# Expert stage in plain fp32 on column groups of 32 partitions, with 96 slots per expert, block transposes on VectorE and a ring of twelve weight slots

**Trace summary.** The page is one execution under the profiler, slowest core; times in us unless marked ns, Lnnn a source line. Parts: engine busy times, 40 slices in busy tenths (PEclk is TensorE's granted clock), DMA queues, the critical chain, the costliest instruction groups (busy, mean ns, idle before and its releaser), DMA issues.

```text
span 1112.7 us, 14261 instructions
## 1 busy us (share of the span) xinstructions
PE 936.2 (84%) x5274; PEld 766.6 (69%) x5274; DVE 788.0 (71%) x780; ACT 614.1 (55%) x709; POOL 280.5 (25%) x241
## 2 busy tenths in 40 slices
PE   5799888499839999999999329994899999999970
PEld 2699844397637888888887115883688888888850
DVE  0698787743647989898987181246679989898946
ACT  1543355412426887878786031133477878878731
POOL 3267432300410212212122330003311222212014
PEclk9899978789869999999999759995899999999995
DMA  9956288640886999999999992022889999999905
GB/s 368 307 202 238 85 303 315 238 170 2 347 350 230 361 388 384 377 381 373 372 369 364 303 355 114 1 77 97 296 299 381 369 374 374 375 381 373 384 34 189
DMA packets 82239, 314.25 MB, mean 282 GB/s; under 512 B 16243, under 2 KB 35035, under 8 KB 57488
## 3 DMA queue, kind: packets, MB, share of 16 engines
q1 hardware_dynamic: 59840, 272.12, 65.4%
q0 software_dynamic: 17184, 39.35, 9.6%
q10 hardware_dynamic: 5168, 2.15, 0.7%
HBM read 308.48 MB, written 25.32 MB: 300 GB/s over the span
## 4 chain that ended last, share of the span: by engine, by line
PE 76%; DVE 8%; DMA 7%; ACT 4%; issue 3%; POOL 1%; ACTq 1%; SPq 0%; POOLq 0%; DVEq 0%
PE ps L618 70%; PE ps L915 2%; DMA xs<-h,di 2%; PE ps L932 1%; DMA raw<-in_w_in_even 1%; DMA raw<-in_w_mod 1%; DMA gb<-ysl,di 1%; DMA ysl<-yrow,gtab 1%; DVE y L1794 1%; DMA par<-modd 1%; PE ps L676 1%; ACT H L1124 1%; ACTq L1108 0%; DVE rt L1374 0%; DVE gb L1791 0%
## 5 line engine op out<-in xcount | busy, mean ns | idle before, releaser
L1482 DVE TENSOR_TENSOR L<-raw,H 128x2048 fp32r<-128x2048 f32 x144 | 329.9, 2292 | 70.0 <-ACT H L1124 66.6
L618 PE MATMUL ps<-H,hTh 128*128 128x512 f32 (+1 forms) x912 | 330.6, 362 | 6.5 <-DVE hTl L1733 4.1
L1124 ACT ACTIVATE H<-raw 128x2048 fp32r<-128x2048 f32 x144 | 276.3, 1919 | 94.0 <-PE ps L618 86.8
L618 PE MATMUL ps<-L,hTh 128*128 128x512 f32 (+1 forms) x912 | 324.3, 356 | 0.0
L618 PE MATMUL ps<-H,hTl 128*128 128x512 f32 (+1 forms) x912 | 324.1, 355 | 0.0
L618 PEld LDWEIGHTS ps<-H,hTh 128*128 128x128 f32 x912 | 176.7, 194 | 31.2 <-issue 5.3
L618 PEld LDWEIGHTS ps<-L,hTh 128*128 128x128 f32 x912 | 175.8, 193 | 23.2
L618 PEld LDWEIGHTS ps<-H,hTl 128*128 128x128 f32 x912 | 176.3, 193 | 21.5
L570 POOL DMA_INDIRECT ysl<-yrow,gtab x32 | 43.7, 1367 | 437.6 <-ACT yrow L1321 409.9
L1482 DVE TENSOR_TENSOR Lx<-raw,Hx 128x2048 fp32r<-128x2048 f32 x48 | 109.9, 2289 | 9.0 <-ACT Hx L1124 9.0
L1124 ACT ACTIVATE Hx<-raw 128x2048 fp32r<-128x2048 f32 x48 | 92.1, 1919 | 36.0 <-PE ps L618 34.9
(11 more groups left out here) (249 smaller groups left out, 1170.0 us busy)
## 6 DMA issues: line engine op xcount, KB each, us to landing
raw<-in_w_gate_exp SPq DMA_DIRECT2D x64, 1024.0 KB, 7.1
raw<-in_w_up_exp SPq DMA_DIRECT2D x64, 1024.0 KB, 7.2
raw<-in_w_down_exp SPq DMA_DIRECT2D x64, 1024.0 KB, 8.2
raw<-in_w_mod SPq DMA_DIRECT2D x48, 1024.0 KB, 8.3
raw<-in_w_in_even SPq DMA_DIRECT2D x10, 1024.0 KB, 14.2
par<-modd POOLq DMA_DIRECT2D x10, 1024.0 KB, 8.7
raw<-in_w_out_even SPq DMA_DIRECT2D x4, 1024.0 KB, 10.4
raw<-in_w_fnet SPq DMA_DIRECT2D x4, 1024.0 KB, 17.8
```

The source lines that it names most:

```text
L618: return nc.tensor.matmul(out, a, b, start=start, stop=stop)
L1124: nc.scalar.activation(hi_lo(n, 1)[0][:, 0, :], raw[:, r % RAW, :], ACT.Copy).then_inc(s_hi, 1)
L1482: nc.vector.tensor_tensor(b[:, 0, :], raw[:, ring(base + n) % RAW, :], a[:, 0, :].bitcast(f32), ALU.subtract).then_inc(s_lo, 1)
```

**Old kernel.**

| | us |
|---|---|
| median of 3 runs | 1113.73 (1108.72 to 1120.33) |
| the profiled execution | 1114.68 |
| span of its trace | 1112.7 |
| mean granted TensorE clock | 0.914 of full |
| TensorE busy | 936.2 (84%) |
| VectorE busy | 788.0 (71%) |
| ScalarE busy | 614.1 (55%) |
| GpSimd busy | 280.5 (25%) |
| DMA | 314.25 MB, mean 282 GB/s |

**Reference program.**

```python
g_p, g_idx = lax.top_k(softmax(x @ w_rg + b_rg), 1)        # best of 4 groups
e_p, e_idx = lax.top_k(softmax(e_sel), 2)                  # best 2 of its 4 experts
weights = g_p * e_p / sum(e_p)
hid = silu(x @ w_gate[e]) * (x @ w_up[e])                  # 1024 -> 512
out = sum over the two experts of weights * (hid @ w_down[e])   # 512 -> 1024
```

**Change tried.**

- The experts' matmuls become plain fp32, without splits, `H`, `L`, `Hx` and `Lx`. An expert has 96 slots (`CAP`) in three groups of 32 (`GROUPS`). For each group s and each of 8 (4 for down) chunks of the contraction, four matmuls j with 32 stationary columns and 256 moving columns write to partitions 32j to 32j+31: for gate and up 128 columns of each, for down 256 columns. That is 96 + 48 matmuls for an expert.
- A group's slots lie four times over the partitions: partition p holds slot 32s + p % 32, and p // 32 says which quarter of the row. So a 1 KB quarter row is gathered and scattered on its own, with indices in a new table `stab`; an expert takes three gathers and three scatters of 128 indices.
- `xg` and `hid` are turned by VectorE's 32 x 32 block transposes (`x_transposed`, and in `hidden`) in place of TensorE's transposes, the copies and the splits.
- The weights run through `wring`, 12 slots of 1 MB, which lies over `raw`, `H` and `L`. The six slots of `raw` can be loaded as before, the six others once the projection that uses `H` and `L` is done (`s_unit`). A slot is free when TensorE has used it (`s_pair`, `s_dn`).
- `x_picked` makes 96 columns in place of 128, `y_rows` is one copy in place of two, and all three blocks of `h` are made by VectorE (three L1721 in place of one, no L1284, no L552).
- TensorE's order within `expert(e)`: gate and up of e (`into_hidden`, two halves), then down of e-1 (`out_of_hidden`, two halves). The loop stays six turns of two experts.
- The overflow path runs above 96 tokens, in up to three passes.

```diff
+CAP = 96
+GROUPS = 3
+RING = 2 * RAW
...
+        wring = place("wring", RING * UNIT, f32, [RING, UNIT], over=16512)
...
+            def load_expert(l, e, at, u, i=None):
+                m = transfer(at, u)
+                if m >= RING:
+                    done, n = expert_freed(l, m - RING)
+                    sp.wait_ge(done, n if i is None else i * 4 + n)
+                elif m < RAW:
+                    sp.wait_ge(*freed(spot(STREAM[l] + m) - RAW))
+                else:
+                    sp.wait_ge(s_unit, (WF, END)[l])
+                sp.dma_start(wring[:, m % RING, :], expert_src(l, e, (0, 2, 1, 3, 4, 5)[u])).then_inc(s_raw[m % RING], 16)
...
-                for t in (1, 2):
-                    pool.wait_ge(s_hs, 2 * l + t)
-                    nc.gpsimd.tensor_tensor(h[:, t, :], h[:, t, :], par[:, 0, 1, :], ALU.add).then_inc(s_h, 1)
...
                 def gather(e):
-                    pool.indirect_dma_start(
-                        out=(xg, xg1)[e % 2][:], out_offset=None, in_=xs,
...
+                    for s in range(GROUPS):
+                        pool.indirect_dma_start(
+                            out=xg3[e % 2][:, s, :], out_offset=None, in_=xs4,
...
                 def scatter(e):
-                    pool.wait_ge(s_yev, 2 * (NE * l + e + 1))
...
+                    pool.wait_ge(s_yev, NE * l + e + 1)
+                    for s in range(GROUPS):
+                        pool.indirect_dma_start(
+                            out=ysl4, out_offset=bass.IndirectOffsetOnAxis(ap=stab[:, 16 * s + e:16 * s + e + 1], axis=0),
...
+                def into_hidden(e, half, i=None):
+                    m = transfer(e, 2 * half)
+                    wait_load(m, i)
+                    wait_load(m + 1, i)
+                    w = wring[:, m % RING:m % RING + 2, :].rearrange("p g (k n) -> p k g n", k=4)
                     for k in range(4):
...
+                        kk = 4 * half + k
+                        for s in range(GROUPS):
+                            for j in range(4):
+                                last = mm(hid_ps[32 * j:32 * j + 32, s, :, :], xT[:, e % 2, s, 32 * kk:32 * kk + 32],
+                                          w[:, k, :, 128 * j:128 * j + 128], kk == 0, kk == 7)
+                    last.then_inc(s_pair, 1)
...
+                def out_of_hidden(e, half, i=None):
+                    m = transfer(e, 4 + half)
+                    wait_load(m, i)
+                    w = wring[:, m % RING, :].rearrange("p (k n) -> p k n", k=2)
                     for k in range(2):
...
+                        for s in range(GROUPS):
+                            for j in range(4):
+                                last = mm(ps[32 * j:32 * j + 32, 5 + s, 0:256], hT[:, e % 2, s, 32 * kk:32 * kk + 32],
+                                          w[:, k, 256 * j:256 * j + 256], kk == 0, kk == 3)
+                    last.then_inc(s_dn, 1)
 
                 def expert(e, i=None):
-                    pe.wait_ge(s_xtl, count(2 * (NE * l + e + 1), i, 2))
+                    pe.wait_ge(s_xT, count(NE * l + e + 1, i, 1))
                     if e or l:
-                        pe.wait_ge(s_sg, count(NE * l + e, i, 1))
+                        pe.wait_ge(s_hid, count(NE * l + e, i, 1))
                     into_hidden(e, 0, i)
                     into_hidden(e, 1, i)
...
                     if e:
-                        pe.wait_ge(s_htl, count(NE * l + e, i, 1))
+                        pe.wait_ge(s_hT, count(NE * l + e, i, 1))
                         if e > 1 or l:
-                            pe.wait_ge(s_yev, count(2 * (NE * l + e - 1), i, 2))
+                            pe.wait_ge(s_yev, count(NE * l + e - 1, i, 1))
                         out_of_hidden(e - 1, 0, i)
-                    hid_transposes(e, i)
-                    if e:
                         out_of_hidden(e - 1, 1, i)
...
                 def y_rows(e, i=None):
...
+                    act.wait_ge(s_dn, count(2 * (NE * l + e + 1), i, 2))
                     if e or l:
-                        act.wait_ge(s_ysc, count(16 * (NE * l + e), i, 16))
...
+                        act.wait_ge(s_ysc, count(48 * (NE * l + e), i, 48))
+                    nc.scalar.activation(yrow3, ps[:, 5:8, 0:256], ACT.Copy).then_inc(s_yev, 1)
...
+                for t in range(TB):
+                    nc.vector.scalar_tensor_tensor(out=h[:, t, :], in0=h[:, t, :], scalar=small[:, 3 + t:4 + t],
+                                                   in1=par[:, 0, min(t, 1), :], op0=ALU.mult, op1=ALU.add).then_inc(s_h, 1)
...
+                def x_transposed(e, i=None):
+                    dve.wait_ge(s_xT, count(NE * l + e, i, 1))
+                    dve.wait_ge(s_xg[e % 2], count(48 * ((NE // 2 - 1 + e % 2) * l + (e + 1) // 2), i, 24))
+                    if e > 1 or l:
+                        dve.wait_ge(s_pair, count(2 * (NE * l + e - 1), i, 2))
+                    nc.vector.transpose(xT[:, e % 2, :, :].rearrange("p s (k n) -> p s k n", k=8),
+                                        xg3[e % 2].rearrange("p s (n k) -> p s k n", k=8)).then_inc(s_xT, 1)
```

More of the change, by code:

```diff
@@ L66 @@
 C_EP = 548
[L67 to L71, removed]
+C_P = 616
+C_HALF = 620
+C_SC = 636
+C_SEL = 637
+C_ES = 657
+C_ET = 660
+C_N = 663
 C_ALL = C_N + 128
@@ L153, in build @@
         hTl = place("hTl", 3 * D, f32r, [8, TOK])
+        xT = place("xT", 1536, f32, [2, GROUPS, 256], over=o_th)
+        hT = place("hT", 768, f32, [2, GROUPS, 128], over=o_th + 6144)
         kT = place("kT", 2048, f32, [4, 512], over=o_th)
@@ L189, in build @@
         pairs = [(ga, gb), (xg, yrow), (place("ga2", 1024, over=o_th), place("gb2", 1024, over=o_th + 4096))]
[L190 removed]
+        oh = place("oh", 288, f32, [3, CAP], over=o_s + 12288)
         iota = place("iota", 128, over=o_s + 16384)
@@ L396, in overflow_pool @@
             cnt = pool.value_load(mxi[0:1, 0:1], min_val=0, max_val=TOK)
-            with pool.If(cnt > 128):
-                for b in (1, 2):
+            with pool.If(cnt > CAP):
+                for b in (1, 2, 3):
                     with pool.Fori(0, NE) as e:
@@ L995, in _ @@
                 cnt = pe.value_load(mxi[0:1, 0:1], min_val=0, max_val=TOK)
-                with pe.If(cnt > 128):
-                    for b in (1, 2):
+                with pe.If(cnt > CAP):
+                    for b in (1, 2, 3):
                         with pe.Fori(0, NE) as e:
@@ L1034, in overflow_act @@
             cnt = act.value_load(mxi[0:1, 0:1], min_val=0, max_val=TOK)
-            with act.If(cnt > 128):
-                for b in (1, 2):
+            with act.If(cnt > CAP):
+                for b in (1, 2, 3):
                     with act.Fori(0, NE) as e:
@@ L1334, in expert @@
-                    hid_hi(e, i)
-                    if e and n + 5 < 6 * NE:
-                        split_unit(l, n + 5, i)
                     if e:
                         y_rows(e - 1, i)
-                x_hi(0)
+                act.wait_ge(s_xtp, l + 1)
+                for b in range(2):
+                    last = nc.scalar.activation(
+                        xT[:, 0, :, 128 * b:128 * b + 128].rearrange("p s (k n) -> p k s n", k=4),
+                        ps[:, b, :].rearrange("p (k n) -> p k n", k=4)[:, :, 0:CAP].rearrange("p k (s n) -> p k s n", s=GROUPS), ACT.Copy)
@@ L1341, in _ @@
+                last.then_inc(s_xT, 1)
                 expert(0)
```

335 lines of the change are left out of this document (125 added, 210 removed).

**Predicted.** TensorE was taken to set the pace, with the DMA some 10% behind. Gains of 30.9 us in layer 0 and 35.8 in layer 1, together 66.7, took the profiled 1114.7 us to 1048, median 1047; range 1025 to 1098.

**Outcome.** The edit saved 6.5% of the run time.

| | before | after |
|---|---|---|
| median of the runs, us | 1116.7 (4 runs: the three above and one more) | 1043.78 (4 runs, 1039.34 to 1045.55) |
| the profiled execution, us | 1114.68 | 1045.55 |
| span of its trace, us | 1112.7 | 1043.7 |
| TensorE busy, us | 936.2 | 869.1 |
| VectorE busy, us | 788.0 | 372.2 |

After to before is 0.935, 95% interval 0.9285 to 0.9415: faster by 6 to 7%.

The account below looks back on a forecast made before the run.

Parts of the forecast that it names:

- layer 0: logits to expert 1: Start of layer 0's expert stage: earlier slot numbers, gather and transposes let expert 1 start at 334.0 us, 7.0 us earlier.
- layer 0: expert 1 to the last copy: Layer 0's expert loop, expert 1 to last output: 272.7 us before, 244.3 after at 15.8 us an expert, gaining 28.4.
- layer 0: tail: Last copy to first gather of row pairs, beside loads: two more scatter DMAs were taken to cost 4.5 us.
- layer 1: logits to expert 1: Start of layer 1's expert stage, loads idle: expert 1 was to start at 795.0 us, 8.5 us earlier.
- layer 1: expert 1 to the last copy: Layer 1's expert loop, expert 1 to last output: 274.3 us before, 244.3 after, gaining 30.0.
- layer 1: tail: Last copy to first gather of row pairs, without loads: two more scatter DMAs were taken to cost 2.7 us.
- all else: Everything outside the two expert stages' starts, loops and tails: claimed to move along unchanged, 0 us.
- The pace: Time per expert in the loop: 17.76 us before, 15.8 after, between TensorE's 15.2 and the DMA's 16.0.
- A DMA that waits for slots is not the limit.: Expert loop before: the load queue waited 435.5 us for free slots, so TensorE and not the DMA sets the pace.
- Output loop: Rival: each expert's copy, scatter, landing, next copy sets the pace; mildly 1088 us, chance 0.20, or badly 1172 us, 0.07.
- Code: Rival: the expert loop's larger body forces an instruction fetch at each of 10 jumps back, costing 38 us: 1085 us, chance 0.12.
- Not as said: Rival: only two column groups overlap in the experts' matmuls, 30 us an expert, some 1550 us; or overflow runs; chance 0.03.

Follow-up runs that it names:

- e1: Changed kernel with the third group of slots cut to the first chunk of the contraction, all transfers kept: 3148 us, as layer 1 ran its overflow path.
- e6: Changed kernel with token blocks 1 and 2 of h made by ScalarE and GpSimd again, in place of VectorE: 1042.97 us.
- e5: Changed kernel with each expert's output scattered twice, first into a table nobody reads, so six scatters an expert in place of three: 1060.9 us.
- e7: Changed kernel with its matmuls reordered, twelve in a row to one column group (six in down) in place of one: 2093.29 us.
- e3: Changed kernel with at most six units loaded or on their way in the ring, in place of twelve: 1049.57 us.

**Why the prediction was right.**

The time forecast was 1047 us and the median 1044. By its steps, gains in us from one profiled execution each:

| step | predicted | measured |
|---|---|---|
| layer 0: logits to expert 1 | 7.0 | 6.6 |
| layer 0: expert 1 to the last copy | 28.4 | 27.5 |
| layer 0: tail | -4.5 | -0.5 |
| layer 1: logits to expert 1 | 8.5 | 8.0 |
| layer 1: expert 1 to the last copy | 30.0 | 34.6 |
| layer 1: tail | -2.7 | -1.7 |
| all else | 0 | -5.5 |
| sum | 66.7 | 69.0 |

**The pace.** I took 15.8 us between TensorE's 15.2 and the transfers' 16.0, nearer the transfers. It is 15.54, and it is TensorE's alone: 288 passes at 0.0540 us, 2% over the 0.0527 read from the earlier trace rows. The passage that the DMA "may lag a little behind TensorE" since the ring holds two experts is what happens, with the transfers at 16.3 us an expert. What I did not see is that the lead lasts for the whole stage, so that none of the lag reaches the time. Of the 15 x 0.26 = 4 us too many, layer 1 shows the gain (34.6); layer 0 loses them again, at the last copy (below) and in expert 1's gate and up, which took 12.20 us in place of 10.55 at a mean granted clock of 0.86, after TensorE's 16.26 us without work.

**"A DMA that waits for slots is not the limit."** The conclusion held, the argument doesn't. In e1 the load queue also waited for slots, over 130 us in layer 0, while TensorE waited on `wring`: a ring whose slots are all on their way also makes the queue wait. The proof is that TensorE does not wait for `wring`, and the landing time says how near it is to doing so.

**The starts.** `route` came 2.8 and 3.6 us earlier for 3.4, by the mechanism named (e6). The scatters took 30.0 us for 28.8 and gather, transposes and handover 10.8 for 12.1. In layer 1 the number is right and its reason not: the gathered rows were turned by 759.5 us, but expert 1 began at 763.18, behind expert 0's hidden values. I had put expert 0's product at 10.1 us; at a mean granted clock of 0.81, between the two levels of 1.2 and 2.4 GHz, behind a one-hot product that ran at 0.50, it took 13.03. The one-hot product saved nothing (11.76 us for 11.73).

**The last copies and tails.** In layer 0 the last copy waited 3.9 us for the scatter before it (TensorE ended at 578.85, the copy began at 582.80), where I had added 2; in layer 1 it did not wait. Each tail grew by less than I took (0.5 us for 4.5 and 1.7 for 2.7), so my floor of two issues for two more DMAs was wrong too; three more in e5 lengthened the tails by 3.9 and 3.7 us, their issues of 1.3 us each and little else.

**The rivals.** *Output loop:* I priced it at 15.8 us, right at TensorE's pace, and gave its two forms 0.27; it is 10.2 us beside loads. The step that failed is "11.8 + 2 x 2.0": 11.8 us was the tail of a stage and not the loop, and a further DMA costs about 1.0 us. (The copy in it is 1.08 us by the earlier trace rows, not 0.9; that changes nothing here.) *Code:* the loop does fetch more,

```profile
q8 instruction: 9, 0.15, 0.3%
```

nine blocks from 345 to 560 us, where the kernel before fetches two, but no gap of TensorE goes with them. *Not as said:* 0.0540 us a pass excludes it; e7 shows what it would have looked like.

**All else** did not move along unchanged: 3.1 us were lost ahead of the first stage (the spread named above covers that), 1.7 won between the stages, 0.5 by shorter copies, and 4.6 lost after the last row pair. The end of the program, from VectorE's last operation to the end of the span, takes 8.1 us in place of 3.6. It takes 8.1 in most variants of the changed kernel too, but 8.9 in e1 and 3.1 in e5, which scatters the most, so it does not simply follow the change. In the trace's own records, though in none of the views, one instruction lasts to the end: GpSimd's closing drain takes 10.5 us in the changed kernel, 5.9 in the kernel before and 5.4 in e5, and the other engines wait for it. What holds it up stays open. The six steps together gained 74.5 us where 66.7 were forecast, and all else lost 5.5; that the total came within 4 us is in part luck.

**What to carry to other kernels.**

A ring deeper than the latency needs is worth its head start: when two resources are within 5% of each other, work out how long the lead lasts, and read it from how the landing time grows. With fp32 matmuls of 32 columns, let neighbours in the order go to different column groups; in this kernel two in a row to the same one were free, three were not. Where a latency-bound transfer starts a stage, let bulk loads that are not yet needed stand aside for it, by no more than the lead can pay.

**What the runs showed that I had not expected.**

- Where two runs to different column groups meet, about four passes of each go side by side (the rows of e7); the rest of a run goes one pass every 0.216 us. As a formula, 0.216 x (1 - 3.9/run) us a pass fits runs of 6, 12 and 24 passes within 2%, and it foretold those of 8 (26.62 us an expert for 26.5) and 4 (15.54 for 15.5). Why it is 3.9 no run shows.
- Six units of 1 MB on their way load as fast as twelve: 16.4 us an expert in e3 from 338 to 453 us, 16.3 to 16.6 in e1.
- The one-hot product takes as long with 96 moving columns as with 128, 11.8 us for 48 passes. Its weight loads are busy for 11.49 of 11.80 us at a granted clock of 0.50, the lower level of 1.2 GHz (layer 1, 736.2 to 748 us), so the columns were not what it waited for. Nor was it the clock: the product took 11.73 us at a mean of 0.80 in the kernel before, and 11.75 to 11.78 at means of 0.50 to 0.64 in the variants.
- VectorE turns 128 x 768 in blocks of 32 in 1.62 us and 128 x 384 in 0.91, inside the 0.5 to 2.5 us that no row of before could narrow.
